# Four edits to a chain of attention, delta-rule, conv and feed-forward layers: add order at two seams, a conv wait, an attention order, the output store

## The diff under test

At the attention seams (banks "lin") the add of square c - 1 ahead of residual c becomes the add of square c - 2 behind it. Conv units 14 and 17 wait for the gate copy in place of b_done. In attention 2 TensorE transposes the second probabilities and multiplies them with the values later among the output products; ScalarE's exponents and VectorE's scaling of the second probabilities move behind the splits of units 4 and 5. The output goes in four transfers of two chunks, each as soon as its two chunks are done.

```diff
--- before.py
+++ after.py
@@ -393,7 +393,8 @@
             if k == 0:
                 split_lo(dve, next_ffn, 0)
             for c in range(C):
-                add_squares_dve(dve, k + 1, c - 1)
+                if banks != "lin":
+                    add_squares_dve(dve, k + 1, c - 1)
                 if k == 2:
                     unit_products(dve, FIRST_UNIT["gdn_out"], 12 + c // 2)
                 if banks == "conv":
@@ -411,6 +412,8 @@
                     src = ps[:, c // 2, (c % 2) * T:(c % 2 + 1) * T]
                 g = half_gate[:, c:c + 1] if gated else 1.0
                 nc.vector.scalar_tensor_tensor(h[:, c], src, g, h[:, c], ALU.mult, ALU.add).then_inc(h_ready, 1)
+                if banks == "lin":
+                    add_squares_dve(dve, k + 1, c - 2)
                 if banks != "lin" and c >= C - SPLIT + 1:
                     split_lo(dve, next_ffn, c - (C - SPLIT + 1))
             if k == 0:
@@ -1962,7 +1965,9 @@
         def conv_pe(pe):
             first = FIRST_UNIT["conv_in"]
             for n in range(20):
-                if n >= 14:
+                if n in (14, 17):
+                    pe.wait_ge(b_cg, (n - 14) // 3 + 1)
+                elif n >= 14:
                     pe.wait_ge(b_done, (n - 14) // 3 + 1)
                 elif n >= 6:
                     pe.wait_ge(a_prod, (n - 6) // 2 + 1)
@@ -2176,10 +2181,11 @@
                 if n == 4:
                     head_values_pe(pe, 1, 0)
                 out_product_pe(pe, 1, 1, n)
-            turn_probs_pe(pe, 1, 1)
             pe.wait_ge(mix_ready, 14)
             for n in range(C):
-                if n == 4:
+                if n == 3:
+                    turn_probs_pe(pe, 1, 1)
+                if n == 6:
                     head_values_pe(pe, 1, 1)
                 out_product_pe(pe, 1, 2, n)
             pe.wait_ge(mix_ready, 15)
@@ -2232,13 +2238,14 @@
             split_hi(act, "pm_out", 2)
             split_hi(act, "pm_out", 3)
             turned_copy_act(act, 1, 0)
-            exponents_act(act, 1, 1, range(4))
             split_hi(act, "pm_out", 4)
             split_hi(act, "pm_out", 5)
+            exponents_act(act, 1, 1, range(0, 2))
             mix_copy_act(act, 1, 0)
-            turned_copy_act(act, 1, 1)
+            exponents_act(act, 1, 1, range(2, 4))
             split_hi(act, "pm_out", 6)
             split_hi(act, "pm_out", 7)
+            turned_copy_act(act, 1, 1)
             mix_copy_act(act, 1, 1)
             split_hi(act, 5, 0)
             split_hi(act, 5, 1)
@@ -2288,10 +2295,10 @@
             split_lo(dve, "pm_out", 2)
             split_lo(dve, "pm_out", 3)
             norm_gain_dve(dve, 9)
-            probs_dve(dve, steps, 1, 1)
             split_lo(dve, "pm_out", 4)
             split_lo(dve, "pm_out", 5)
             mix_low_dve(dve, 0)
+            probs_dve(dve, steps, 1, 1)
             split_lo(dve, "pm_out", 6)
             split_lo(dve, "pm_out", 7)
             mix_low_dve(dve, 1)
@@ -2440,9 +2447,10 @@
                 else:
                     sp.wait_ge(unit_done, n + 1)
                 sp.dma_start(ring[:, n % RING], dram["w"][n + RING]).then_inc(raw_ready[n % RING], 16)
-            sp.wait_ge(out_ready, 8)
-            sp.dma_start(out_dram, u[:]).then_inc(out_done, 16)
-            sp.wait_ge(out_done, 16)
+            for n in range(4):
+                sp.wait_ge(out_ready, 2 * n + 2)
+                sp.dma_start(out_dram[:, 2 * n:2 * n + 2], u[:, 2 * n:2 * n + 2]).then_inc(out_done, 16)
+            sp.wait_ge(out_done, 64)
 
         @block.gpsimd
         def _(pool):
```

## The computation

```python
# first block
u = rms_norm(h, g); h = h + swa_sink_attention(u, ...)      # attention 1, 16 heads, window 128
u = rms_norm(h, g); h = h + conv_glu_ffn(u, ...)
u = rms_norm(h, g); h = h + gated_deltanet(u, ...)
u = rms_norm(h, g); h = h + conv_glu_ffn(u, ...)
# second block, each norm modulated by a condition
x = x + 0.5 * gate * swiglu(...)
x = x + gate * conv_mixers(...)          # a: 31 taps, b: b_gate * conv3(c_gate * b_val)
x = x + 0.5 * gate * swiglu(...)
x = x + 0.5 * gate * swiglu(...)
x = x + gate * pool_moba_mixers(...)     # pooling, and attention 2: 8 heads
x = x + 0.5 * gate * swiglu(...)
return rms_norm_2(x, final_norm)
```

## Where the time went without the edit

| what | value |
|---|---|
| time, median of 3 runs (lowest to highest) | 1841.67 us (1841.4 to 1844.83) |
| the profiled execution's own time | 1845.01 us |
| its span | 1843.2 us |
| TensorE (PE) busy | 1798.8 us, 98% |
| VectorE (DVE) busy | 1360.2 us, 74% |
| ScalarE (ACT) busy | 1012.1 us, 55% |
| granted TensorE clock, mean | 0.995 of full speed |
| chain that ended last | PE 91%, DVE 4%, ACT 3% |

### One profiled run, no edit

The page is one execution under the profiler, slowest core; times in us unless marked ns, Lnnn a source line. Parts: engine busy times, 40 slices in busy tenths (PEclk is TensorE's granted clock), DMA queues, the critical chain, the costliest instruction groups (busy, mean ns, idle before and its releaser), DMA issues.

```text
span 1843.2 us, 31014 instructions
## 1 busy us (share of the span) xinstructions
PE 1798.8 (98%) x12370; PEld 1595.6 (87%) x12370; DVE 1360.2 (74%) x2255; ACT 1012.1 (55%) x1687; POOL 83.1 (5%) x161
## 2 busy tenths in 40 slices
PE   7999999999999999999999999999999999999998
PEld 6888888889888888889888888788888888988887
DVE  3758888866765158888888958598989887767664
ACT  3557754766665157664655411555556555456553
POOL 0000000000000000000101100010101010000000
PEclk9999999999999999999999999999999999999999
DMA  5256568433322255558787933588878887536552
GB/s 192 92 183 206 185 214 316 141 110 112 118 91 70 92 189 200 193 199 327 257 290 276 351 127 115 198 305 284 320 253 301 281 315 250 172 115 205 188 189 92
DMA packets 102382, 373.94 MB, mean 203 GB/s; under 512 B 11392, under 2 KB 11552, under 8 KB 101984
## 3 DMA queue, kind: packets, MB, share of 16 engines
q1 hardware_dynamic: 79920, 289.88, 44.8%
q0 software_dynamic: 22320, 82.09, 13.1%
HBM read 370.85 MB, written 1.08 MB: 202 GB/s over the span
## 4 chain that ended last, share of the span: by engine, by line
PE 91%; DVE 4%; ACT 3%; issue 1%; DMA 0%; DVEq 0%; SPq 0%; ACTq 0%
PE ps L509 39%; PE ps L512 21%; PE ps L516 3%; PE ps L1250 3%; PE ps L1973 3%; PE ps L517 3%; PE ps L518 3%; PE ps L887 2%; PE ps L600 2%; PE ps L1999 2%; PE ps L1072 1%; PE ps L1347 1%; PE ps L1358 1%; ACT weights_hi L473 1%; DVE weights_lo L480 1%
## 5 line engine op out<-in xcount | busy, mean ns | idle before, releaser
L480 DVE TENSOR_TENSOR weights_lo<-weight_ring,weights_hi 128x1024 fp32r<-128x1024 f32 x477 | 582.7, 1222 | 154.0 <-ACT weights_hi L473 153.1
L473 ACT ACTIVATE weights_hi<-weight_ring 128x1024 fp32r<-128x1024 f32 x477 | 500.8, 1054 | 195.5 <-PE ps L509 122.3
L509 PE MATMUL ps<-u_halves,weights_hi 128*128 128x512 f32 x2176 | 536.7, 391 | 2.6 <-DVE u_halves L379 1.8
L509 PEld LDWEIGHTS ps<-u_halves,weights_hi 128*128 128x128 f32 x2176 | 400.3, 188 | 83.8 <-DVE u_halves L379 3.4
L512 PE MATMUL ps<-u_halves,weights_lo 128*128 128x256 f32 x2176 | 304.5, 283 | 0.0
L512 PEld LDWEIGHTS ps<-u_halves,weights_lo 128*128 128x128 f32 x2176 | 288.1, 191 | 10.2
L509 PE MATMUL ps<-act_halves,weights_hi 128*128 128x512 f32 x952 | 231.3, 391 | 0.0
L509 PEld LDWEIGHTS ps<-act_halves,weights_hi 128*128 128x128 f32 x952 | 173.5, 188 | 32.4
L710 DVE SCALAR_TENSOR_TENSOR ffn_tiles<-ffn_tiles,cond 128x1024 f32<-128x1024 f32 x144 | 175.2, 1218 | 4.0 <-DMA ffn_tiles<-in_ada 3.8
L622 ACT ACTIVATE ffn_tiles<-ps 128x512 f32<-128x512 f32 x136 | 80.8, 594 | 158.2 <-PE ps L512 158.1
L516 PE MATMUL ps<-u_halves,weights_hi 128*128 128x256 f32 x488 | 145.3, 298 | 8.0 <-DVE u L1744 6.0
(11 more groups left out here) (280 smaller groups left out, 2094.6 us busy)
## 6 DMA issues: line engine op xcount, KB each, us to landing
weight_ring<-in_w SPq DMA_DIRECT2D x545, 512.0 KB, 3.8
ffn_tiles<-in_ada POOLq DMA_DIRECT2D x144, 512.0 KB, 5.7
scaled<-gates_scratch POOLq DMA_DIRECT2D x8, 512.0 KB, 6.1
arena<-in_alibi POOLq DMA_DIRECT2D x1, 1536.0 KB, 6.7
h<-in_x SPq DMA_DIRECT2D x4, 256.0 KB, 4.1
out<-u SPq DMA_DIRECT2D x1, 1024.0 KB, 3.9
consts<-in_consts SPq DMA_DIRECT2D x1, 704.0 KB, 9.4
cond<-in_cond SPq DMA_DIRECT2D x1, 512.0 KB, 10.2
```

The costliest lines, as they stand in the source:

```text
L473: nc.scalar.activation(w_slot(s)[0], ring[:, n % RING], ACT.Copy).then_inc(hi_ready, 1)
L480: nc.vector.tensor_tensor(lo, ring[:, n % RING], hi.bitcast(F32), ALU.subtract).then_inc(lo_ready, 1)
L509: return nc.tensor.matmul(ps[:, bank], hi, halves, start=start, stop=stop, skip_group_check=True)
```

## Timing with the edit

The kernel needs nearly the same time, 0.4% less.

| | before | after |
|---|---|---|
| time, median (lowest to highest) | 1841.78 us (1839.75 to 1844.88, 6 runs) | 1833.51 us (1831.68 to 1834.69, 6 runs) |
| span of the profiled execution | 1843.2 us | 1832.5 us |
| TensorE busy | 1798.8 us | 1794.8 us |

The ratio of the times is 0.996, 95% interval 0.9948 to 0.9972: 8.3 us less by the medians, 5.2 to 9.6 us by the interval. By the ratio itself it is 7.4 us.

A forecast was written before the change was run, and what follows sets the result against it. TensorE, busy 98% of the span, was taken as the bound, so only its idle places and the end count: 0.8 + 2.2 + 2.3 + 1.3 = 6.6 us saved, giving 1835.1 us, range 1832.7 to 1838.2.

The forecast's parts named there:

- The seams: Attention seams: later adds cut VectorE's 1.30 us chunk to 0.40 + 0.34, saving 0.8 us (first attention) and 2.3 (second).
- The new order of attention 2: Attention 2: 1.24 us of TensorE idle goes, but the first residual waits for VectorE's splits, so 0 is saved.
- The conv: Before conv unit 14: all 2.2 us of TensorE's idle wait go and the later steps follow TensorE.
- The output: End of the kernel, 4.25 us from issue to end: a quarter left for the last transfer saves 1.3 us.
- The sum: Whole kernel: 0.8 + 2.2 + 2.3 + 1.3 = 6.6 us saved, giving 1835.1 us.
- The way to slower: Second probabilities 2.5 us later, four transfers ending 1 us later, conv gain paid back: about 1843 us; slower 0.04.

## Review

### Why the kernel got faster, and which steps of the prediction missed

**The main cause.** Waits of TensorE in three stages and the last transfer got shorter by 6.5 us together, read from stages of the same traces: 0.92 us at attention 1's seam, where the adds no longer hold the residuals up; 1.55 us in the conv, where unit 14 no longer waits for a product that its bank doesn't need (3.25 us less the 1.7 of the clock's fall; 1.57 with the old wait put back alone); 2.33 us in attention 2 with its seam, by the later adds and the new order; 1.71 us at the end, where only a quarter of the output is stored behind the last scaling. With each of the four edits put back alone its stage was longer again. The rest of the measured 8.3 us (1841.78 to 1833.51) goes, as far as the runs show, to a second effect of the same edits, fewer falls of TensorE's granted clock.

**The seams: right in mechanism, in attention 2 too large.** The forecast was that VectorE's chain of residual, wait for ScalarE's square and add shrinks from 1.30 us a chunk to about 0.74, and that 0.8 us and 2.3 us come of it in the two attentions. The last chunk takes 0.72 us, and the stages are 0.92 and 2.33 us shorter. But the 2.33 us are not the adds' alone.

**The new order of attention 2: forecast 0, wrong.** The step was that the first residual waits for VectorE's splits, so TensorE's earlier products add nothing. The first part holds. It overlooks the last residual: once the adds no longer hold the residuals up, they wait for TensorE's output products. With the new order undone and the later adds kept the stage takes 28.95 us, with both 28.41, with the new order alone 30.73, with neither 30.74. In the trace with the order alone the clock fell in the seam; up to the sums over the partitions it is 0.2 us ahead of the kernel before. So the order is worth about 0.2 us alone and 0.54 us beside the adds, which alone give 1.79 us, less than the 2.3 forecast for them. The two misses cancelled in the sum.

**The conv: forecast 2.2 us, mis-sized.** "All 2.2 us go, and the later steps follow TensorE" failed in its second half: VectorE works without a gap behind the earlier start and can't follow by as much, and TensorE waits 0.65 us for VectorE's third product before the output products. With the old wait put back alone the stage was 1.57 us longer, in an execution in which the clock didn't fall.

**The clock: missed altogether.** The profile before had its sign: in the conv, units 14 and 15 took 8.86 us and the four units behind them 13.98.

```profile
1129.79 13.98 PE L1973 MATMUL ps<-u,weight_ring 128*128 128x256 f32 x64
```

Behind the 2.21 us in which TensorE stood idle before unit 14 the granted clock fell from 1.00 to 0.50, the lower level of 1.2 GHz, which cost 1.7 us. The Trainium skill, "TensorE: Matmul & The Clock Gate", section "HAM oscillation — how this bites in real kernels", tells of this pattern: a wait between bursts of products lets the clock drop, and the next burst starts slow. In its example the waits are for transfers, of about 3 to 5 us; in this trace 2.21 us behind VectorE were enough, but not in each execution: in a profile of the kernel with the conv wait put back the clock stayed at 1.00 behind the same 2.21 us.

That filling idle time takes falls away is shown by five throw-away products put into the kernel before at each of two idle times, the one in the conv and the one at attention 2's seam. With no wait shortened, the mean clock was 0.997 or more in all 11 executions, where the kernel before had 0.996 or less in 20 of 40, and the time fell from 1841.57 to 1837.79 us (ratio 0.9988, interval 0.9978 to 0.9997, so 0.6 to 4.1 us). The whole change takes the idle time in the conv away and shortens the one at the seam, and none of its 6 executions is below 0.997. With either the conv wait or the earlier adds at the seams put back, 4 of 10 executions are below.

Where those falls lay isn't shown, since the mean clock doesn't tell it. A mean lower by 0.002 is 3.7 us of clock in 1843 us, more than one fall of 1.7, so by this estimate most executions below 0.997 have other falls too. The profile before has four ahead of its end, near 344, 380, 1123 and 1163 us, and of these places only the one at 1123 us is behind an idle time that was filled; the filled kernel's profile has none of the four. How much of the 8.3 us is the clock's isn't settled either: the stages leave 1.8 us for it, and the kernel after took 5.3 us less than the kernel before in executions of 0.997 or more (1838.8 to 1833.51), which leaves 3.0. Which of the two idle times brings more is open as well.

**The output: forecast 1.3 us, measured 1.71.** The forecast took a quarter of the data for the last transfer, without a row for what stays fixed. A transfer of 1024 KB took 3.9 us from issue to landing, one of 256 KB 2.1 us, and three of the four are issued while VectorE still scales. With one transfer put back alone the time from the last scaling to the end was 4.33 us against 2.56. The Trainium skill, "DMA: Bandwidth & Descriptors", section "Anatomy of one DMA — SWDGE (gpsimd) path", splits a transfer's time into a fixed part and one that grows with the bytes, for transfers that GpSimd issues; the two figures here, for SyncE's, go with that form, since a quarter of the bytes takes over half of the time, but two figures can't show it.

**The sum.** 6.6 us were forecast, the stages give 6.5 and the times 8.3: 1833.51 us lies within the range of 1832.7 to 1838.2, 1.6 us below the forecast; the clock was not in the sum. That the sum fits the stages so well is partly luck: the conv was taken 0.6 us too large and the adds of attention 2 0.5, the output 0.4 and the new order 0.5 too small.

**The way to slower**, to about 1843 us, needed the second probabilities of attention 2, now computed later, to hold up TensorE, four transfers to cost more than one, and the conv's gain to be paid back at its next wait. Only the last happened, and only by 0.65 us.

### What to carry to other kernels

Where a chain of two engines goes A, wait for B, A again, let A work on the item before: the wait for B's latency goes, and what was hidden behind it (here TensorE's products) becomes the next limit, so an edit that is worth little alone (0.2 us here) can be worth more beside it (0.54 us). Read a wait of TensorE together with the products behind it: if the same number of them takes longer than elsewhere, look at the granted clock of that stretch before the wait alone is put into a sum. Kernels whose times spread by several microseconds are compared by stages of their traces, mark to mark, as well as by medians.

### What the runs showed of the hardware

The fall of the granted clock behind an idle time of TensorE of 2.2 to 2.6 us isn't certain: the same 2.21 us in the conv gave 0.50 in one execution and 1.00 in another, and the seam of attention 2 went to 0.50 behind 2.62 us in one kernel and stayed at 1.00 behind 2.47 us in another. A third wait, of 2.36 us among the conv's output products, stands in all eight traces, the kernel after among them; the clock fell behind it in five and not in three. What decides was not tried.

In the conv a fall cost 1.7 us. At the seam of attention 2 it met TensorE's products of constants, whose results nobody waits for (ten records took 3.84 us there, 2.32 at full clock), and cost less: the first feed-forward product came 33.02 us behind the first transposes (1609.58 to 1642.60), against 32.41 in the kernel before (1616.60 to 1649.01), whose clock stayed at 1.00 there.

The spread of the times went down with the falls: in 6 runs each the kernel before ranged over 5.1 us and the kernel after over 3.0, and with the two idle times filled the kernel before ranged over 3.8 us (11 runs) where it ranged over 7.6 without (15 runs).
